# A second output group in seven products in a two-layer streaming encoder, with other times for its operand sums and another queue for some transfers

## The chip, the core and the metric

The kernel runs on one core of a Trainium2 chip, in one launch. TensorE (PE in the profile) multiplies, VectorE (DVE) and ScalarE (ACT) work elementwise, GpSimd (POOL) here only issues transfers, and SyncE (SP) issues most of the others. The engines run side by side. Each takes its own instructions strictly in the order in which they were written, and an instruction that waits for a semaphore holds up everything behind it on its engine. The metric is the device time of the whole program in microseconds (us), lower is better.

## The reference

Two layers over x (1024 tokens, 2048 features, float32), then a final RMSNorm:

```python
for l in range(DEPTH):                                   # DEPTH = 2
    h = _rmsnorm(x, norm_gain[l])
    proj = jnp.einsum('bsd,de->bse', h, w_in[l])         # 2048 -> 4352
    q, k, v, g_attn, x_rnn, g_rnn = jnp.split(proj, splits, axis=-1)
    attn = _swa_sink_attention(q, k, v, sinks[l], cos, sin)
    xc = _causal_conv(x_rnn, conv_w[l], conv_b[l])
    rnn = _rg_lru(xc, w_rgate[l], b_rgate[l], w_igate[l], b_igate[l], lru_param[l])
    mixed = jnp.concatenate([attn * jax.nn.silu(g_attn), rnn * jax.nn.silu(g_rnn)], axis=-1)
    x = x + jnp.einsum('bse,ed->bsd', mixed, w_out[l])   # 2048 -> 2048
return _rmsnorm(x, final_gain)
```

`_rg_lru` multiplies the convolved `xc` by two block-diagonal gate matrices (a sigmoid each) and runs a linear recurrence over the tokens.

## The kernel before

**Halves, layers, groups, slots.** The tokens are worked in two halves of 512 (h = 0, 1), each through both layers (l = 0, 1). Below, (h, l) names such a pass. A pass has 25 weight groups of 256 output columns: 17 of the input projection (group 0 to 16) and 8 of the output projection (`PG` = 17, so groups 17 to 24). Each group has 8 slots, so a pass has 200 slots, s = 0 to 199, and group g starts at slot 8g. Every engine's program is written as one loop over the slots, and the tables of numbers (`T_AT`, `R0`, `G0`, `MS` and others) say in which slot an engine does what. So these tables set the order of instructions on an engine, while semaphores set the time.

**Products in three parts.** A float32 product is made of three matmuls on fp32r parts, high by high, high by low and low by high. ScalarE casts the high part of each weight unit (L942) and VectorE subtracts for the low part (L1344). A unit of weights is 128 x 512, 256 KB, and has 12 matmuls. SyncE loads unit u + 6 when unit u is done (`RING` = 6), and ScalarE and VectorE split unit u + 3 in the slot of unit u (`AHEAD` = 3).

**Seven products.** A plain group has 8 units, 96 matmuls of 512 columns (L719). For the groups in `SEVEN`, half of the group's units are done as a 2 x 2 block product with seven multiplications in place of eight: 4 plain units (48 matmuls of 512 columns, L719) and 7 units of half the tokens (84 matmuls of 256 columns, L740). Four of the seven are "lead" units, done in the slots of the group before, and three are "late" ones. In the output projection the groups 19 to 24 are done so, and 19 to 23 in the last pass. The seven products need sums of weight blocks, which GpSimd builds ahead in DRAM by copying and accumulating transfers (`weight_sums`, L631 and L637), in batches of one or two groups, and sums of operand blocks, which the core builds in SBUF.

**Operand sums.** For each of four pairs of `mixed` tiles, VectorE makes four sums (`operand_sums`, L1381 to L1384, 128 x 256 each) in slot `T_AT`[n], ScalarE casts them in the next slot (`xsum_cut_hi`, L950, 128 x 1024) and VectorE subtracts for the low part, also in the next slot (`operand_sums_lo`, L1390). In the output projection `T_AT` is (126, 128, 136, 143). The results lie over buffers whose contents are done with: `q`, the end of `mixed`.

**The gates of the recurrence.** For each of 8 tiles j of `x_rnn`, from slot `R0`[j] on (48, 56, 64, 72, 88, 96, 104, 112): VectorE does the convolution's taps in slots R0 + 1 and R0 + 2 (L1604 to L1609), ScalarE casts in R0 + 3 (L1129), VectorE makes the low part of `xcut` in R0 + 4 (`conv_lo`, L1621, two instructions), and in R0 + 5 TensorE multiplies it by the gate matrix (`gate`, L867). That matmul stands in TensorE's order between units of weights. For the last tile these are the slots 112 to 117.

**Who loads what.** SyncE's queue carries the weights, and between them the residual `x` that comes back into SBUF (slots 127, 129, to 141), the kept `x` of pass (1, 1) (slots 1 to 4), the finished half (four stores of 1 MB in pass (1, 0), slots 22, 30, 38 and 46) and the next half's input (slots 148 and 196 of pass (0, 1)). `OPENS` says at which batch GpSimd waits for which slot before it goes on.

## Time and profile before

| what | value |
|---|---|
| median of 3 runs | 2288.71 us (2285.85 to 2288.94) |
| the profiled execution | 2291.39 us, span 2289.6 us |
| TensorE | 2278.3 us busy, 14446 matmuls, granted clock 0.999 |
| VectorE, ScalarE busy | 1567.5 us (68%), 1313.7 us (57%) |
| weights `wall<-in_w`, from issue to landing | 494 transfers of 256 KB, median 2.8 us |
| DRAM traffic | 222 GB/s over the span |

The span is the time from the first to the last instruction of the profiled execution; what lies around it is 1.8 us. Times in rows are counted from the span's start. A pass lasts some 570 us: slot 0 of (0, 1), (1, 0) and (1, 1) lies at about 578, 1149 and 1715 us.

### The profile page before, as it was taken

How to read it: one execution, taken by the hardware profiler on the slowest of the kernel's cores; microseconds unless marked ns; L12 is line 12 of the kernel's file. 1: busy time of each engine (PE TensorE's matmuls, PEld its weight loads, DVE VectorE, ACT ScalarE, POOL GpSimd, SP SyncE). 2: the span in 40 equal slices, each digit the busy share in tenths (PEclk: the TensorE clock that was granted, in tenths of full speed). 3: DMA queues.
4: the chain of work that ended last, by engine and by line, in shares of the span. 5: the costliest groups of instructions: out<-in, count | busy, mean ns of one | idle time of the engine just before them, and what ended most of it. 6: DMA issues, size and time to landing. Idle time of an engine off the chain costs nothing.

```text
span 2289.6 us, 38210 instructions
## 1 busy us (share of the span) xinstructions
PE 2278.3 (100%) x14446; PEld 1940.8 (85%) x14446; DVE 1567.5 (68%) x2594; ACT 1313.7 (57%) x2536; POOL 84.7 (4%) x138
## 2 busy tenths in 40 slices
PE   9999999999999999999999999999999999999998
PEld 7878888899888888889987888888988888888898
DVE  7658878656546876856677777686568468778555
ACT  6558666444445867645665576663446557566444
POOL 0110000000111000000010000000001100000000
PEclk9999999999999999999999999999999999999999
DMA  8988777544788877644476466664447746666444
GB/s 246 240 247 264 240 243 237 157 134 143 198 243 235 261 236 239 213 142 139 138 231 182 158 206 195 219 190 147 139 134 255 194 134 198 205 201 199 139 134 152
DMA packets 173271, 447.01 MB, mean 195 GB/s; under 512 B 20768, under 2 KB 25120, under 8 KB 167200
## 3 DMA queue, kind: packets, MB, share of 16 engines
q1 hardware_dynamic: 165744, 381.56, 52.3%
q0 software_dynamic: 6912, 62.92, 11.6%
q8 instruction: 114, 1.87, 0.3%
q14 instruction: 69, 0.57, 0.1%
q10 hardware_dynamic: 432, 0.10, 0.0%
HBM read 365.85 MB, written 141.56 MB: 222 GB/s over the span
## 4 chain that ended last, share of the span: by engine, by line
PE 95%; DMA 2%; DVE 2%; ACT 1%; issue 0%; POOL 0%; DVEq 0%; ACTq 0%; POOLq 0%
PE proj L719 71%; PE proj L740 18%; DMA wall<-in_w 2%; PE ps_at L848 2%; PE ps_at L823 1%; PE ps_at L867 1%; PE proj L759 1%; DMA wall<-in_blocks 0%; DVE wcut L1344 0%; ACT wcut L942 0%; ACT gy L1048 0%; PE proj L786 0%; PE ps_at L674 0%; DVE mixed L1828 0%; DVE rstd L1457 0%
## 5 line engine op out<-in xcount | busy, mean ns | idle before, releaser
L719 PE MATMUL proj<-operand,wcut 128*128 128x512 f32 x7512 | 1747.9, 391 | 3.5 <-DVE gy L1476 2.2
L719 PEld LDWEIGHTS proj<-operand,wcut 128*128 128x128 f32 x7512 | 1400.9, 188 | 302.6 <-issue 8.6
L1344 DVE TENSOR_TENSOR wcut<-wall,wcut 128x512 fp32r<-128x512 f32 x799 | 549.9, 688 | 548.0 <-ACT wcut L942 541.2
L942 ACT ACTIVATE wcut<-wall 128x512 fp32r<-128x512 f32 x798 | 501.7, 629 | 605.2 <-DMA wall<-in_w 326.4
L740 PEld LDWEIGHTS proj<-operand,wcut 128*128 128x128 f32 x1476 | 187.8, 191 | 6.5
L740 PE MATMUL proj<-operand,wcut 128*128 128x256 f32 x1476 | 189.8, 283 | 0.0
L740 PE MATMUL proj<-xsum_out,wcut 128*128 128x256 f32 x1104 | 136.8, 283 | 0.0
L740 PEld LDWEIGHTS proj<-xsum_out,wcut 128*128 128x128 f32 x1104 | 134.9, 192 | 0.6
L740 PE MATMUL proj<-xsum_in,wcut 128*128 128x256 f32 x864 | 111.8, 284 | 0.0
L740 PEld LDWEIGHTS proj<-xsum_in,wcut 128*128 128x128 f32 x864 | 107.9, 191 | 3.5 <-issue 1.7
L1048 ACT ACTIVATE gy<-proj 32x512 f32<-32x512 f32 x144 | 85.0, 590 | 15.5 <-PE proj L719 8.7
L1100 ACT ACTIVATE prob<-ps_at,stat 128x128 f32<-128x128 f32 x256 | 90.3, 367 | 0.7
L1139 ACT ACTIVATE sqr<-ps_at,pars 64x512 f32<-64x512 f32 x64 | 43.8, 685 | 59.0 <-PE ps_at L867 58.5
L1113 ACT ACTIVATE mixed<-ps_at 64x256 f32<-64x256 f32 x128 | 48.6, 380 | 42.6 <-PE ps_at L848 38.6
L1005 ACT ACTIVATE sqr<-x 128x512 f32<-128x512 f32 x62 | 37.0, 635 | 55.9 <-DVE x L1654 55.9
L1654 DVE TENSOR_TENSOR x<-proj,x 128x512 f32<-128x512 f32 x62 | 39.9, 686 | 39.7 <-PE proj L719 39.6
L631 POOL DMA_DIRECT2D weight_sums<-in_blocks x32 | 16.1, 511 | 1353.3 <-PE proj L719 1353.1
L1439 DVE TENSOR_TENSOR acc<-acc,sqr 128x512 f32<-128x512 f32 x80 | 55.2, 690 | 4.9 <-ACT sqr L1005 0.2
L637 POOL DMA_DIRECT2D weight_sums<-in_blocks x64 | 51.0, 861 | 178.9 <-DMA weight_sums<-weight_sums 97.1
L1100 ACT ACTIVATION_READ_ACCUMULATOR prob<-ps_at,stat 128x1 f32 x256 | 52.8, 206 | 0.0
L1539 DVE TENSOR_TENSOR gy<-proj,rstd 128x512 f32<-128x512 f32 x56 | 38.5, 687 | 18.9 <-PE proj L719 18.3
L1607 DVE SCALAR_TENSOR_TENSOR xc<-xr,pars,xc 128x512 f32<-128x512 f32 x64 | 47.9, 749 | 1.4
(186 smaller groups left out, 1734.2 us busy)
## 6 DMA issues: line engine op xcount, KB each, us to landing
wall<-in_w SPq DMA_DIRECT2D x494, 256.0 KB, 2.8
weight_cuts<-wcut SPq DMA_DIRECT2D x126, 512.0 KB, 4.0
wcut<-weight_cuts SPq DMA_DIRECT2D x126, 512.0 KB, 4.1
weight_sums<-in_blocks POOLq DMA_DIRECT2D x84, 512.0 KB, 6.5
wall<-weight_sums SPq DMA_DIRECT2D x164, 256.0 KB, 2.7
wall<-in_blocks SPq DMA_DIRECT2D x141, 256.0 KB, 2.8
weight_sums<-weight_sums POOLq DMA_DIRECT2D x28, 512.0 KB, 5.0
x<-in_xt SPq DMA_DIRECT2D x16, 512.0 KB, 3.7
```

What stands on the lines that cost most here:

```text
L637: pool.dma_start(sums[SUMS[to], l, g:g + size].rearrange("g r e -> (g r) e"), blocks[WHOLE[what], l, g:g + size].rearrange("g r e -> (g r) ...
L719: last = pe.matmul(bank_of(l, 2 * g + m)[:, :], wcut[:, n % RING, a, c:c + P], operand[:, k, b, :], start=(i == 0 and k == 0), stop=(k == ...
L740: last = pe.matmul(bank_of(l, 2 * g + m)[:, HT * half:HT * half + HT], wcut[:, n % RING, a, P * i:P * i + P], src, start=(kind == "lead" a ...
L848: last = pe.matmul(ps_v[HD * i:HD * i + HD, t, :, :], vkey[kv][rows, 2 * c + b, :], probT[rows, :, i, :, SB * b:SB * b + SB], start=b == 0 ...
L942: act.activation(wcut[:, u % RING, 0, :], wall[:, u % RING, 1, :], ACT.Copy).then_inc(w_hi, 1)
L1048: act.activation(gy[dst:dst + 32, 1, :], bank_of(l, tile)[src:src + 32, :], ACT.Copy).then_inc(shift_done, 1)
L1100: act.activation(prob[:, odd, i, pair, :], ps_s[:, odd, i, pair, :], ACT.Exp, scale=HD ** -0.5, bias=stat[:, 1, odd, i, pair:pair + 1], ac ...
L1113: act.activation(mixed[HD * odd:HD * odd + HD, TPK * kv:TPK * kv + TPK, t0:t0 + CH], ps_v[HD * i:HD * i + HD, :, odd, :], ACT.Copy).then_i ...
L1139: act.activation(r_in[a:a + HD, :], ps_at[a:a + HD, 3, :], ACT.Tanh, scale=0.5, bias=pars[a:a + HD, l, C_BR + j:C_BR + j + 1]).then_inc(r_ ...
L1344: dve.tensor_tensor(wcut[:, u % RING, 1, :], wall[:, u % RING, 1, :], wcut[:, u % RING, 0, :].bitcast(F32), ALU.subtract).then_inc(w_lo, 1)
L1439: ins = dve.tensor_tensor(acc[:, :], acc[:, :], sqr[:, k % 2, :], ALU.add)
L1607: mark(dve.scalar_tensor_tensor(xc[:, :], src, wc, xc[:, :], ALU.mult, ALU.add))
```

## The change

- **`SEVEN`** begins at `PG + 1`: group 18 is done in seven products too, in all four passes.
- **`T_AT`** of the output projection is (113, 115, 127, 135), in the order of pairs (0, 1, 3, 2). Pair 3's sums now lie over `prob` and `probT`, and only pair 2 waits for the low parts of `mixed`. The identity matrix that the end needs moves from `probT` to `kboth`.
- **Batches of weight sums**: the output projection has 7 groups a layer instead of 6, so there are 18 batches instead of 16. GpSimd does them in stretches of 5, 5, 1, 2, 1 and 4 (before: 5, 6, 2 and 3). In the stretch of pass (1, 0), slot 4, the second batch has one group where it had two.
- **Queues**: `x` coming back, `x` kept, the stores of the finished half and the next half's input are issued by ScalarE, at the end of its slot's work, with the waits that they had; the second part of the next input moves from slot 196 to slot 199.
- The last residual waits for the `x` tiles that come back.

```diff
-SEVEN = {(h, l): (*IN_SEVEN[h, l], *range(PG + 2, PG + (7 if (h, l) == (LAST, DEPTH - 1) else 8)))
+SEVEN = {(h, l): (*IN_SEVEN[h, l], *range(PG + 1, PG + (7 if (h, l) == (LAST, DEPTH - 1) else 8)))
...
-T_AT = {(h, l, "out"): (126, 128, 136, 143) for h in range(HALVES) for l in range(DEPTH)}
+T_AT = {(h, l, "out"): (113, 115, 127, 135) for h in range(HALVES) for l in range(DEPTH)}
...
-T_ORDER = {(h, l, "out"): (0, 1, 2, 3) for h in range(HALVES) for l in range(DEPTH)}
+T_ORDER = {(h, l, "out"): (0, 1, 3, 2) for h in range(HALVES) for l in range(DEPTH)}
...
-OPENS = {5: (0, 1, 1), 11: (1, 0, 4), 13: (1, 1, 8)}
+OPENS = {5: (0, 1, 1), 10: (0, 1, 128), 11: (1, 0, 4), 13: (1, 0, 128), 14: (1, 1, 9)}
...
-        idn = probT[:, 0, 0, 0, :]
+        idn = kboth[:, 0, 0:P]
...
-        t_at = {"out": [(q_end if i < 2 else mixed_end) - (2 - i % 2) * t_size for i in range(NPAIR)]}
+        t_at = {"out": [q_end - 2 * t_size, q_end - t_size, mixed_end - 2 * t_size, prob_at]}
...
-                                sp_.dma_start(out[h - 1, :, a:b, :], x[:, a:b, :]).then_inc(stored[a // 4], 16)
...
-                        if l == 1 and s == O0 + (OG - 1) * UPG + 4 and h < LAST:
...
+                                act.wait_ge(scaled, (h - 1) * KT + b)
+                                act.dma_start(out[h - 1, :, a:b, :], x[:, a:b, :]).then_inc(stored[a // 4], 16)
...
+                        if l == 1 and s == O0 + (OG - 1) * UPG + 7 and h < LAST:
...
-                if i >= 2:
-                    dve.wait_ge(op_lo, at_op(h, l, 1, AT + RT // 2 * (i - 1) - 1))
+                if i == 2:
+                    dve.wait_ge(op_lo, at_op(h, l, 1, AT + RT // 2 - 1))
+                if i == 3:
+                    dve.wait_ge(pt_done, per_layer(h, l, NP, NP))
```

VectorE in pass (0, 0), slots 113 to 116, before. The rows `wcut` are weight splits, `sqr` and `mu` belong to the recurrence's tile 6, `xc` is the convolution of tile 7, `gy` and `mixed` are output gates, and the last row is the `xcut` that TensorE's gate matmul in slot 117 reads:

```order
L1344 TENSOR_TENSOR wcut<-wall,wcut 128x512
L1607 SCALAR_TENSOR_TENSOR xc<-xr,pars,xc 128x512
L1609 SCALAR_TENSOR_TENSOR xc<-xr,pars,xc 128x512
L1539 TENSOR_TENSOR gy<-proj,rstd 128x512
L1544 SCALAR_TENSOR_TENSOR gy<-gt,gy 128x512
L1556 TENSOR_TENSOR mixed<-mixed,gy 128x512
L1344 TENSOR_TENSOR wcut<-wall,wcut 128x512
L1637 SCALAR_TENSOR_TENSOR mu<-sqr,mu 128x512
L1614 TENSOR_TENSOR gwcut<-gw,gwcut 128x2x128
L1344 TENSOR_TENSOR wcut<-wall,wcut 128x512
L1621 TENSOR_TENSOR xcut<-xc,xcut 64x512 x2
```

The same place in the changed program, from slot 115 on (L1354 is the weight split, L1633 the `xcut`):

```order
L1354 TENSOR_TENSOR wcut<-wall,wcut 128x512
L1393 TENSOR_TENSOR xraw_out_59<-mixed 128x256
L1394 TENSOR_TENSOR xraw_out_59<-mixed,xraw_out_59 128x256
L1395 TENSOR_TENSOR xraw_out_59<-mixed 128x256
L1396 TENSOR_TENSOR xraw_out_59<-mixed,xraw_out_59 128x256
L1649 SCALAR_TENSOR_TENSOR mu<-sqr,mu 128x512
L1626 TENSOR_TENSOR gwcut<-gw,gwcut 128x2x128
L1354 TENSOR_TENSOR wcut<-wall,wcut 128x512
L1402 TENSOR_TENSOR xsum_out_51<-xraw_out_59,xsum_out_51 128x1024
L1633 TENSOR_TENSOR xcut<-xc,xcut 64x512 x2
```

Pair 1's four sums and its low part now stand ahead of the `xcut`; pair 0's stand the same way in slots 113 and 114. In all four passes the order here is this one, but for the places of the weight splits.

TensorE where the seven products of the output projection begin, pass (0, 0), before:

```order
L867 MATMUL ps_at<-xcut,gwcut 128x512 x2
L719 MATMUL proj<-operand,wcut 128x512 x348
L740 MATMUL proj<-operand,wcut 128x256 x12
L719 MATMUL proj<-operand,wcut 128x512 x12
L740 MATMUL proj<-xsum_out_50,wcut 128x256 x3
```

and now:

```order
L832 MATMUL ps_at<-xcut,gwcut 128x512 x2
L684 MATMUL proj<-operand,wcut 128x512 x252
L705 MATMUL proj<-operand,wcut 128x256 x12
L684 MATMUL proj<-operand,wcut 128x512 x12
L705 MATMUL proj<-xsum_out_50,wcut 128x256 x3
```

The first lead unit comes one group, 96 matmuls of 512 columns, earlier: in slot 140 instead of slot 148.

## Rows read from the trace of the kernel before

**Rows 1.** The page: busy us (share of span); granted clock in 40 slices.
```profile
PE 2278.3 (100%) x14446; PEld 1940.8 (85%) x14446; DVE 1567.5 (68%) x2594; ACT 1313.7 (57%) x2536; POOL 84.7 (4%) x138
...
PEclk9999999999999999999999999999999999999999
```

**Rows 2.** Timeline, PE, pass (0, 0): start us, us, engine, line, what, count.
```profile
460.88 8.35 PE L719 MATMUL proj<-operand,wcut 128*128 128x512 f32 x36
...
481.88 8.35 PE L719 MATMUL proj<-operand,wcut 128*128 128x512 f32 x36
...
570.06 16.52 PE L719 MATMUL proj<-operand,wcut 128*128 128x512 f32 x72
586.42 0.62 PE L801 MATMUL ps_at<-xcut,ones_r 128*128 128x512 f32 x2
```

**Rows 3.** Timeline, PE weight load, gate of tile 5, pass (0, 0).
```profile
311.73 0.30 PEld L867 LDWEIGHTS ps_at<-xcut,gwcut 128*128 128x128 f32 x2 [0.39 <-DVE xcut L1621]
```

**Rows 4.** By tile `xsum_out`: count, ns min/median/max; timeline, DVE, slot 128.
```profile
L950 ACT ACTIVATE xsum_out<-xraw_out x16: 1060/1062/1063, 382.9 to 2126.8; 128x1024 fp32r<-128x1024 f32 x16
L1390 DVE TENSOR_TENSOR xsum_out<-xraw_out,xsum_out x16: 1224/1226/1227, 384.1 to 2130.6; 128x1024 fp32r<-128x1024 f32 x16
...
386.18 0.42 DVE L1381 TENSOR_TENSOR xraw_out<-mixed 128x256 f32<-128x256 f32 x1
...
387.90 0.68 DVE L1539 TENSOR_TENSOR gy<-proj,rstd 128x512 f32<-128x512 f32 x1
```

**Rows 5.** Timeline, DVE and PE, pass (0, 0), slots 113 to 117.
```profile
344.69 0.69 DVE L1344 TENSOR_TENSOR wcut<-wall,wcut 128x512 fp32r<-128x512 f32 x1 [1.84 <-ACT wcut L942]
345.42 0.49 DVE L1627 TENSOR_SCALAR sqr<-sqr,decay 128x512 f32<-128x512 f32 x1
...
354.40 1.40 DVE L1621 TENSOR_TENSOR xcut<-xc,xcut 64x512 fp32r<-64x512 f32 x2
...
358.72 0.62 PE L867 MATMUL ps_at<-xcut,gwcut 128*128 128x512 f32 x2
```

**Rows 6.** The same of pass (0, 1).
```profile
916.15 0.48 DVE L1627 TENSOR_SCALAR sqr<-sqr,decay 128x512 f32<-128x512 f32 x1
...
925.13 1.40 DVE L1621 TENSOR_TENSOR xcut<-xc,xcut 64x512 fp32r<-64x512 f32 x2
...
929.45 0.62 PE L867 MATMUL ps_at<-xcut,gwcut 128*128 128x512 f32 x2
```

**Rows 7.** The same of pass (1, 0).
```profile
1492.38 0.69 DVE L1344 TENSOR_TENSOR wcut<-wall,wcut 128x512 fp32r<-128x512 f32 x1 [2.60 <-ACT wcut L942]
...
1498.87 1.41 DVE L1621 TENSOR_TENSOR xcut<-xc,xcut 64x512 fp32r<-64x512 f32 x2
...
1502.90 0.63 PE L867 MATMUL ps_at<-xcut,gwcut 128*128 128x512 f32 x2
```

**Rows 8.** The same of pass (1, 1).
```profile
2053.07 0.69 DVE L1344 TENSOR_TENSOR wcut<-wall,wcut 128x512 fp32r<-128x512 f32 x1 [1.68 <-ACT wcut L942]
...
2059.57 1.40 DVE L1621 TENSOR_TENSOR xcut<-xc,xcut 64x512 fp32r<-64x512 f32 x2
...
2064.51 0.63 PE L867 MATMUL ps_at<-xcut,gwcut 128*128 128x512 f32 x2
```

**Rows 9.** Timelines PE, ACT; stretches (clock, DMA share, GB/s last); landings: pass (1, 0).
```profile
1217.14 7.08 PE L719 MATMUL proj<-operand,wcut 128*128 128x512 f32 x23 [1.81 <-DVE gy L1476]
...
1210.23 0.63 ACT L942 ACTIVATE wcut<-wall 128x512 fp32r<-128x512 f32 x1 [4.56 <-DMA wall<-in_w]
...
1190.00:1214.00 24.00, 24.00 (x107) 19.89 (x106) 15.75 (x29) 11.02 (x19) 4.29 (x7) 1.00 0.89 249
...
1217.50:1221.00 3.50, 3.50 (x10) 2.73 (x9) 3.34 (x7) 3.37 (x6) 0.00 (x0) 0.51 0.96 259
...
wall<-in_w SPq DMA_DIRECT2D x10, 256.0 KB, 6.1
```

**Rows 10.** Stretch, pass (0, 1), slots 136 to 143.
```profile
979.00:1001.00 22.00, 22.00 (x99) 18.22 (x98) 15.15 (x25) 9.49 (x14) 0.00 (x0) 1.00 0.33 97
```

## What the change will do to the time

> **What bounds the kernel now.** I read the page's busy times first: TensorE is busy for 2278.3 of 2289.6 us, at the full clock [rows 1]. So the span is the sum of what TensorE does, plus some 11 us in which it does nothing. A change can gain only by giving TensorE less work or by removing one of its few waits, and whatever makes TensorE wait is paid in full. VectorE and ScalarE are idle for a third of the span and more, and that says nothing here: what counts is how late each result comes relative to the TensorE instruction that reads it. So I next read the timeline of TensorE for the price of its work [rows 2], and then, place by place, VectorE's timeline beside it [rows 5 to 8]. The last thing is the one long wait of TensorE, in pass (1, 0) [rows 9].
>
> **Term 1, the products.** A group in seven products repeats every 481.88 - 460.88 = 21.00 us [rows 2]. Plain units: 72 matmuls of 512 columns take 586.42 - 570.06 = 16.36 us, 0.227 us each, so a plain group of 96 takes 21.8 us. Each group that changes over saves 0.8 us, and the four of them 3.2 us: **-3.2**. The saving is small because 84 matmuls of 256 columns stand in for 48 of 512 and these cost more than half as much.
>
> The Trainium skill, page "TensorE: Matmul & The Clock Gate", section "Back-to-back issue gap", gives a warm gap of about N/2.4 + 2.5 ns. An estimate from that page would be 48 x 215.8 - 84 x 109.2 ns = 1.2 us a group and 4.7 us in all. The rows show 227 ns where it has 216, so the trace disagrees, and the sum goes by the rows.
>
> **Term 2, what the new group asks of the other engines.** It adds 3 weight units a pass, each a cast and a subtraction of about 0.7 us, and some short additions, in slots 136 to 151. VectorE is busy for 15.15 us and ScalarE for 9.49 us of 22 in slots 136 to 143 [rows 10], and two of the operand sums leave this stretch. I price it at nothing. The cover is that idle third; without it each 0.7 us would count.
>
> **Term 3, the operand sums in slots 113 to 116.** This is where I expect most of the change. The order shows that the sums of pairs 0 and 1 and their low parts now stand on VectorE ahead of the `xcut` of tile 7, which TensorE's gate matmul in slot 117 reads. What they cost: four sums from 386.18 to 387.90, so 1.7 to 1.8 us, and 1.23 us for the low part [rows 4]. For two pairs that is 2 x (1.8 + 1.23) = 6.1 us.
>
> What cover is there? In pass (0, 0) VectorE waits for ScalarE's cast until 344.69, and from 345.42 to 355.80 it is busy without a gap; the `xcut` ends at 354.40 + 1.40 = 355.80 and the gate matmul starts at 358.72 [rows 5]. The cover is 2.9 us. VectorE cannot begin sooner, since its first split there waits for ScalarE, and the sums stand behind that split. So `xcut` would end at 361.9, and TensorE would stand still for 6.1 - 2.9 = 3.2 us and about 0.1 more for the wait. Pass (0, 1) has the same distances: busy from 916.15, `xcut` at 926.53, gate at 929.45 [rows 6]. That TensorE waits at just such a gate when `xcut` is late is seen already in the trace of before, by 0.39 us at tile 5 [rows 3].
>
> In the second half VectorE has a gap of 2.60 us ahead of the split at 1492.38 [rows 7] and of 1.68 us ahead of the one at 2053.07 [rows 8], both until ScalarE has cast a weight that lands late. These gaps take up the sums of pair 0. Behind them come the low part of pair 0, which waits about 0.3 us for ScalarE's cast of 1.06 us [rows 4], then pair 1: 1.55 + 1.8 + 1.23 = 4.6 us. The covers are 1502.90 - 1500.28 = 2.6 us and 2064.51 - 2060.97 = 3.5 us, so 2.1 and 1.2 us of waiting with 0.1 for the wait. Together: 3.3 + 3.3 + 2.1 + 1.2, **+9.9**.
>
> After each of these waits TensorE is later by what it waited, so VectorE's backlog relative to it is about 3 us, and I see nothing behind the gate with less cover than that.
>
> **Term 4, the clock.** In pass (1, 0) TensorE waits 1.81 us at 1217.14, and in the 3.5 us behind it the granted clock is 0.51, the lower of its two levels, 1.2 GHz [rows 9]. At half speed 3.5 us lose 1.7 us. I expect the same after the two waits of 3.3 us, which are longer than that one: 2 x 1.7, **+3.4**. The wait of 2.1 us may or may not bring it, and I leave it out of the sum.
>
> **Term 5, GpSimd's transfers.** The wait at 1217.14 goes back to late weights. Between 1190 and 1214 the DMA engines are 0.89 busy and the weight loads of 1190 to 1220 take a median of 6.1 us to land; ScalarE stands until 1210.23 [rows 9], and everything behind on ScalarE and VectorE, the evacuation of the query tile in the end, is late. In the changed program the second batch of this stretch has one group for two, so the transfers that meet these loads are half as large. TensorE's wait there is short, and the queue in front of it was held for 4.56 us, so a landing that is 2 us sooner would remove it. I take it as gone, with what the clock lost behind it: 1.8 + 1.7, **-3.5**. The other bound is 0, if the landings stay as they are.
>
> The two new stretches, at slot 128 of (0, 1) and of (1, 0), have room in the first (DMA share 0.33 [rows 10]). In the second the returning `x` is under way too. There VectorE and ScalarE are late at worst by such a landing as above, and I take 0, with up to +3 for the range.
>
> **Term 6, the queues.** ScalarE gets 41 issues. I bound one from both sides by 0 and by the 0.6 us of a cast of 512 columns. At most one or two fall in a slot, on an engine that is idle for 43% of the time, so 0 to +1 in all, and I take 0. The waits move too: behind ScalarE's wait for the scaled tiles in slots 22, 30, 38 and 46 stand its weight casts, and VectorE waits for those. VectorE scales these tiles two slots earlier, which is the cover. SyncE loses waits that stood in front of weight loads, but those loads leave as soon as a unit is done, six units ahead, so nothing is gained. The second part of the next input is asked for three slots later, and it is needed in slot 4 of the next pass and later, so it stays covered.
>
> The Trainium skill, page "DMA: Bandwidth & Descriptors", section "Issuing engines are not separate DMA queues", says that all issuing engines share the same 16 DMA engines, and that another issuer saves only issue time. By it the move would bring no bandwidth, which leaves the 0 of this term as it is.
>
> **Sum.** -3.2 + 9.9 + 3.4 - 3.5 = +6.6 us. Against the profiled execution that is a span of 2296.2 us and a time of 2298.0 us. That execution, with 2291.4 us, lies 2.7 us above the median of the runs, so for the median I add the same 6.6 to 2288.7: **2295.3 us**, 0.29% slower.
>
> **The rivals.**
>
> *Waits, but at the full clock.* The three longest waits cost what they last and no more. Then the sum is -3.2 + 9.9 - 3.5 = +3.2, 2291.9 us. For it: the clock stands at 9, full, in all 40 slices [rows 1], although TensorE waits some 11 us in all, so short waits leave it alone. Against it: the one wait of comparable length did bring it down.
>
> *VectorE is in time after all: faster.* The gate matmul waits for nothing if the added 6.1 us on VectorE lie ahead of its slot-113 split, or if the real addition on the way is under the cover, 2.9 us. Then only terms 1 and 5 are left: 2288.7 - 6.7 = 2282.0 us, or 2285.5 us if term 5 does not come. What speaks for it is the gaps in the second half, which take up one of the pairs. What speaks against it is 10 us without a gap in the first half. The point from which it decides is 2.9 us of delay.
>
> *Crowded transfers.* The new stretches meet the returning `x`, and the wait at 1217 stays. Then the waits of term 3 are there, plus up to 3 us: 2288.7 - 3.2 + 13.3 + 3 = 2301.8 us. For it: the DMA share was 0.89 where batches, weights and other traffic met. Against it: in slots 128 to 143 a low part of weights has more room than in slots 16 to 24.
>
> *The sums of weights are not ready.* With two more batches and other stretches a seven-product unit could wait for GpSimd. But by the table of openings the tightest batch, for group 9 of pass (1, 1), is opened in slot 9 and first used in slot 68, 59 slots of some 2.7 us later. I give it no price and no chance of its own.
>
> **How the numbers follow.** A change under 0.2%, 4.6 us, cannot be told from none, so "same" reaches from 2284.1 to 2293.3 us. The forecast gets 0.50, with its own range of 2293.3 to 2300 us (the bounds: term 5 at 0 adds 3.5, a third fall of the clock 1.7, one less takes 1.7). The full clock gets 0.17, "same". VectorE in time gets 0.16, of which 0.12 is faster and 0.04 same. Crowded transfers get 0.17, slower. That makes 0.12 faster, 0.21 same, 0.67 slower. The range reaches from 2283.5 to 2303.5 us: it leaves out half of the fast case and the top of the crowded one.
>
> **What would show each step.** In the trace of after: groups 18 to 24 of each pass at 21.0 us each (term 1). An idle row of TensorE ahead of the gate of tile 7, released by `xcut`, of 3.3, 3.3, 2.1 and 1.2 us in the four passes (term 3), with `xcut` ending 6.1 us later relative to VectorE's first split there in the first half. Two stretches of lower clock at about 362 and 932 us (term 4). No wait of TensorE near slot 24 of pass (1, 0), and weights landing there in less than 6.1 us (term 5). No new wait in slots 128 to 152 (terms 2 and 5). The forecast is wrong if the gates of tile 7 start on time, or if TensorE waits in a place that is not named here.

## The result, and the profile after the change

| | before | changed |
|---|---|---|
| median of 6 runs each | 2288.31 us | 2296.30 us |
| lowest to highest | 2285.85 to 2289.28 | 2295.51 to 2300.56 |
| profiled execution, its span | 2291.4, 2289.6 us | 2296.0, 2294.2 us |

The ratio is 1.0039, with a 95% interval of 1.0029 to 1.005. The medians differ by 8.0 us, the changed kernel being the slower; the ratio would give 8.9 us. For the runs below too, the difference of the medians and the recorded ratio can be 1 to 3 us apart. Forecast were 2295.3 us. The two profiled executions differ by only 4.6 us, because the one of before held the wait of [rows 9], which comes up again below.

The page of the changed kernel, as in [rows 1] (busy us, share of the span, instructions):

```profile
PE 2276.8 (99%) x14590; PEld 1946.1 (85%) x14590; DVE 1581.8 (69%) x2622; ACT 1324.0 (58%) x2556; POOL 95.2 (4%) x154
...
PEclk9999999999999999999999999999999999999999
```

TensorE is busy for 1.5 us less, although it works through two stretches at the lower clock, and the span, 2294.2 us, is 4.6 us longer, so it now stands idle for 17.4 us where it was 11.3. The digits of the clock are the same, since stretches of a few us are lost in slices of 57 us. The list of TensorE's waits names where it stands (engine, tile and line, who was waited for: us in total, times, longest us):

```profile
PE ps_at L832 <- DVE xcut L1633: 7.6, 5, 2.8
PE proj L684 <- DVE wcut L1354: 1.5, 1, 1.5
...
PE proj L705 <- DVE proj L1420: 0.9, 1, 0.9
```

The first row is the gate, the place that was forecast (four of its five waits are at tile 7). The other two are in a place that was forecast to be free of waits. The timeline of TensorE at the gates of tile 7, all four passes, answers to [rows 5] to [rows 8] (start, duration, then in brackets the idle time before it and its releaser):

```profile
359.71 1.15 PE L832 MATMUL ps_at<-xcut,gwcut 128*128 128x512 f32 x2 [2.81 <-DVE xcut L1633]
...
933.17 1.17 PE L832 MATMUL ps_at<-xcut,gwcut 128*128 128x512 f32 x2 [2.81 <-DVE xcut L1633]
...
1507.68 0.74 PE L832 MATMUL ps_at<-xcut,gwcut 128*128 128x512 f32 x2 [0.76 <-DVE xcut L1633]
...
2069.29 0.74 PE L832 MATMUL ps_at<-xcut,gwcut 128*128 128x512 f32 x2 [0.82 <-DVE xcut L1633]
```

VectorE in front of the first of them, pass (0, 0), from its split in slot 113 on:

```profile
342.72 0.69 DVE L1354 TENSOR_TENSOR wcut<-wall,wcut 128x512 fp32r<-128x512 f32 x1 [1.84 <-ACT wcut L907]
343.44 0.43 DVE L1393 TENSOR_TENSOR xraw_out<-mixed 128x256 f32<-128x256 f32 x1
...
348.38 1.23 DVE L1402 TENSOR_TENSOR xsum_out<-xraw_out,xsum_out 128x1024 fp32r<-128x1024 f32 x1
...
356.99 1.22 DVE L1402 TENSOR_TENSOR xsum_out<-xraw_out,xsum_out 128x1024 fp32r<-128x1024 f32 x1
358.25 1.41 DVE L1633 TENSOR_TENSOR xcut<-xc,xcut 64x512 fp32r<-64x512 f32 x2
```

From the start of the split to the end of the `xcut` it takes 16.9 us, in [rows 5] 355.80 - 344.69 = 11.1 us: 5.8 us more, where the sums were priced at 6.1.

The granted clock behind the first two gates and behind the last two, as in [rows 9] (stretch, length, busy us of PE, PEld, DVE, ACT and POOL, clock, DMA share, GB/s):

```profile
359.70:363.20 3.50, 3.49 (x8) 2.74 (x9) 3.40 (x5) 2.24 (x3) 0.00 (x0) 0.52 0.28 110
933.10:936.60 3.50, 3.43 (x8) 2.75 (x9) 3.37 (x6) 2.21 (x4) 0.00 (x0) 0.52 0.20 83
1507.00:1510.50 3.50, 2.82 (x18) 2.60 (x19) 3.40 (x6) 2.31 (x3) 0.00 (x0) 1.00 0.85 286
2069.00:2072.50 3.50, 3.21 (x20) 2.90 (x21) 3.40 (x6) 1.98 (x3) 0.00 (x0) 1.00 0.83 269
```

In the 3.5 us behind each of the two waits of 2.8 us the granted clock is 0.52: the clock is at its lower level, 1.2 GHz, for 3.4 us, and behind the short ones it stays at the full one.

Two groups in seven products at the start of the output projection, timeline of TensorE in pass (0, 0), answering to [rows 2]. The first lead unit of the new group stands at 424.96, and from 441.80 on the pattern repeats:

```profile
441.80 8.35 PE L684 MATMUL proj<-operand,wcut 128*128 128x512 f32 x36
...
462.80 8.35 PE L684 MATMUL proj<-operand,wcut 128*128 128x512 f32 x36
```

It repeats every 21.00 us, as before. Slot by slot, the time between the starts of the same two matmuls of TensorE, changed kernel less before, in us:

| slots | (0, 0) | (0, 1) | (1, 0) | (1, 1) |
|---|---|---|---|---|
| 2 to 56 | -1.9 | -1.2 | -3.8 | 0.0 |
| 112 to 120, the gate | +4.65 | +4.65 | +0.83 | +1.08 |
| 136 to 152, the new group | -0.8 | +2.2 | -0.8 | -0.8 |

The +4.65 are a wait of about 3.1 and a loss by the clock of about 1.55. The -3.8 are the wait at 1217 and the slow stretch behind it, which aren't there. The -1.9 and -1.2 in the first row are short waits of the first trace of before; the kernel in which only the sums move, below, is without 2.2 us of them in (0, 0) too. The +2.2 are a surprise: the group saves 0.8, but 2.9 us of waiting come with it. ScalarE's timeline in that place (ACTq are transfers that it issues):

```profile
1021.55 0.82 ACTq L1146 DMA_DIRECT2D mixed<-in_xt  x2
1022.40 1.42 ACTq L1148 DMA_DIRECT2D mixed<-in_xt  x3
1023.87 0.63 ACT L907 ACTIVATE wcut<-wall 128x512 fp32r<-128x512 f32 x1 [2.34 <-DMA wall<-in_blocks]
1030.86 0.63 ACT L907 ACTIVATE wcut<-wall 128x512 fp32r<-128x512 f32 x1 [6.36 <-DMA wall<-in_w]
```

and TensorE's there:

```profile
1032.34 3.02 PE L684 MATMUL proj<-operand,wcut 128*128 128x512 f32 x12 [1.54 <-DVE wcut L1354]
1036.30 3.14 PE L705 MATMUL proj<-operand,wcut 128*128 128x256 f32 x24 [0.95 <-DVE proj L1420]
```

ScalarE asks for the first 2 MB of the next half's input in one go, then waits 6.36 us for a weight. The transfers of 1010 to 1036 us (tile, queue, count, KB each, median us from issue to landing) show who is late:

```profile
mixed<-in_xt ACTq DMA_DIRECT2D x3, 512.0 KB, 8.5
wall<-in_w SPq DMA_DIRECT2D x5, 256.0 KB, 7.1
```

How long such a load may take is set by when TensorE reads the unit, and the new group makes that time shorter. The load of the unit that TensorE reads at 1032.34 is issued at 1023.63, and without the wait TensorE would read it right behind the row of matmuls below, at some 1030.6:

```profile
1023.63 0.33 SPq L516 DMA_DIRECT2D wall<-in_w  x1
...
1024.87 5.92 PE L705 MATMUL proj<-xsum_out,wcut 128*128 128x256 f32 x48
```

That is 7.0 us, since five units of half the tokens stand in a row there. In the kernel before, where plain units stand between them, the shortest such distance in this place is 1023.27 - 1014.97 = 8.3 us:

```profile
1014.97 1.77 SPq L515 DMA_DIRECT2D wall<-in_w  x2
...
1023.27 5.63 PE L719 MATMUL proj<-operand,wcut 128*128 128x512 f32 x24
```

### The profile page after: what moved, and what is told of

Its sections match the earlier page's. It is cut to its first block, busy times and chain, and to the rows that moved or that the text cites. A ratio compares the mean times of both kernels' runs of the same rounds, so it can differ in the third digit from the quotient of the medians.

```text
span 2294.2 us, 38624 instructions
## 1 busy us (share of the span) xinstructions
PE 2276.8 (99%) x14590; PEld 1946.1 (85%) x14590; DVE 1581.8 (69%) x2622; ACT 1324.0 (58%) x2556; POOL 95.2 (4%) x154
## 4 chain that ended last, share of the span: by engine, by line
PE 93%; DVE 3%; DMA 2%; ACT 1%; issue 1%; DVEq 0%; POOL 0%; ACTq 0%; POOLq 0%
PE proj L684 69%; PE proj L705 19%; PE ps_at L813 2%; PE ps_at L832 1%; PE ps_at L788 1%; DMA wall<-in_w 1%; PE proj L724 1%; DVE wcut L1354 1%; DMA wall<-in_blocks 0%; ACT wcut L907 0%; DVE xcut L1633 0%; DMA wall<-weight_sums 0%; DVE xsum_out L1402 0%; DVE xc L1619 0%; PE proj L751 0%
## 5 line engine op out<-in xcount | busy, mean ns | idle before, releaser
L684 PE MATMUL proj<-operand,wcut 128*128 128x512 f32 x7320 | 1705.4, 391 | 1.5 <-DVE wcut L1354 1.5
L684 PEld LDWEIGHTS proj<-operand,wcut 128*128 128x128 f32 x7320 | 1365.3, 188 | 291.8 <-issue 8.8
L1354 DVE TENSOR_TENSOR wcut<-wall,wcut 128x512 fp32r<-128x512 f32 x811 | 558.5, 689 | 550.1 <-ACT wcut L907 543.0
L907 ACT ACTIVATE wcut<-wall 128x512 fp32r<-128x512 f32 x810 | 509.3, 629 | 596.2 <-DMA wall<-in_w 306.4
L705 PEld LDWEIGHTS proj<-operand,wcut 128*128 128x128 f32 x1620 | 206.0, 191 | 8.4 <-DVE proj L1420 1.4
L705 PE MATMUL proj<-operand,wcut 128*128 128x256 f32 x1620 | 208.4, 283 | 0.9 <-DVE proj L1420 0.9
L705 PE MATMUL proj<-xsum_out,wcut 128*128 128x256 f32 x1296 | 160.5, 283 | 0.0
L705 PEld LDWEIGHTS proj<-xsum_out,wcut 128*128 128x128 f32 x1296 | 158.2, 192 | 0.6
L596 POOL DMA_DIRECT2D weight_sums<-in_blocks x36 | 18.2, 512 | 1356.5 <-PE proj L684 1356.1
L602 POOL DMA_DIRECT2D weight_sums<-in_blocks x72 | 57.7, 860 | 191.4 <-DMA weight_sums<-weight_sums 103.6
L1551 DVE TENSOR_TENSOR gy<-proj,rstd 128x512 f32<-128x512 f32 x56 | 38.5, 687 | 15.5 <-PE proj L684 14.9
L832 PE MATMUL ps_at<-xcut,gwcut 128*128 128x512 f32 x128 | 41.5, 406 | 7.6 <-DVE xcut L1633 7.6
```

The lines of the kernel that those rows point to most:

```text
L602: pool.dma_start(sums[SUMS[to], l, g:g + size].rearrange("g r e -> (g r) e"), blocks[WHOLE[what], l, g:g + size].rearrange("g r e -> (g r) ...
L684: last = pe.matmul(bank_of(l, 2 * g + m)[:, :], wcut[:, n % RING, a, c:c + P], operand[:, k, b, :], start=(i == 0 and k == 0), stop=(k == ...
L705: last = pe.matmul(bank_of(l, 2 * g + m)[:, HT * half:HT * half + HT], wcut[:, n % RING, a, P * i:P * i + P], src, start=(kind == "lead" a ...
L832: last = pe.matmul(ps_g, gwcut[:, part, a, :], xcut[:, part, :], start=a == 0, stop=a == 1)
L907: act.activation(wcut[:, u % RING, 0, :], wall[:, u % RING, 1, :], ACT.Copy).then_inc(w_hi, 1)
L1354: dve.tensor_tensor(wcut[:, u % RING, 1, :], wall[:, u % RING, 1, :], wcut[:, u % RING, 0, :].bitcast(F32), ALU.subtract).then_inc(w_lo, 1)
```

## The experiments

Theory A was that of the prediction: what makes the kernel slower is that the operand sums of pairs 0 and 1 stand ahead of `xcut`, and it costs what goes beyond the cover of 2.9 us, plus the clock. Theory B, the rival, was that the other edits (the seven products, GpSimd's batches, the queues) have a good part in it. All edits are of the changed kernel unless the text says otherwise. The kernels ran on several chips; each was compared with before on its own chip.

**The sums behind the gate**, the rest of the change as it is:

```diff
-T_AT = {(h, l, "out"): (113, 115, 127, 135) for h in range(HALVES) for l in range(DEPTH)}
+T_AT = {(h, l, "out"): (118, 123, 127, 135) for h in range(HALVES) for l in range(DEPTH)}
```

> The changed kernel with the sums of pairs 0 and 1 in slots 118 and 123 instead of 113 and 115, so behind the xcut of tile 7; all else as changed. Theory (the sums ahead of xcut make TensorE wait): the four waits at the gates of tile 7 (3.2, 3.2, 0.9 and 1.0 us in the changed kernel) and both stretches of low clock go, 11.2 us by the four passes' slots 112 to 120 (4.65 + 4.65 + 0.83 + 1.08), so 2296.3 - 11.2 = 2285 us. Rival (the backlog only moves and holds up TensorE later, at the evacuations or weights): 2290 us or more, with new waits in slots 118 to 128. The wait of about 2.9 us near slot 148 of pass (0, 1) stays by both.

Measured: 2286.49 us (10 runs), before 2287.75 (13 runs), ratio 0.9993 [0.9983, 1.0002], so not told from before. The gate starts behind the matmul before it without a gap:

```profile
349.77 10.82 PE L684 MATMUL proj<-operand,wcut 128*128 128x512 f32 x47
360.43 0.62 PE L832 MATMUL ps_at<-xcut,gwcut 128*128 128x512 f32 x2
```

So this one line takes back 9.3 us (8.0 slower before, 1.3 faster now, each against its own before), and the rest of the change is no loss. What stays is a wait of 2.19 us for a weight split in the place near slot 148 of pass (0, 1). Theory B falls, except there. This trace also has a wait of 1.66 us at the first gate of pass (0, 0), at 162.89, where the changed kernel has 0.37; waits of this size come and go between executions.

**The sums ahead of the gate, alone**, in the kernel before:

```diff
-T_AT = {(h, l, "out"): (126, 128, 136, 143) for h in range(HALVES) for l in range(DEPTH)}
+T_AT = {(h, l, "out"): (113, 115, 136, 143) for h in range(HALVES) for l in range(DEPTH)}
```

> The kernel before with only the sums of pairs 0 and 1 moved, from slots 126 and 128 to 113 and 115. Theory (this move alone makes the loss): 2288.3 + 11.2 = 2299.5 us, waits of 3.2, 3.2, 0.9 and 1.0 us at the gates of tile 7, clock down for 3.4 us after the first two. Rival (the loss needs the new group or GpSimd's new stretches): within 2 us of 2288.3.

Measured: 2300.59 us (4 runs, 2298.83 to 2301.80), ratio 1.0049 [1.0034, 1.0064], 12.8 us slower by the medians. The profiled execution has the same wait, but behind it the full clock:

```profile
360.97 0.73 PE L867 MATMUL ps_at<-xcut,gwcut 128*128 128x512 f32 x2 [2.81 <-DVE xcut L1621]
...
934.71 0.74 PE L867 MATMUL ps_at<-xcut,gwcut 128*128 128x512 f32 x2 [2.82 <-DVE xcut L1621]
```

```profile
360.70:364.20 3.50, 3.23 (x14) 2.70 (x15) 3.37 (x6) 2.65 (x4) 0.00 (x0) 1.00 0.30 119
934.50:938.00 3.50, 3.29 (x14) 2.72 (x15) 3.36 (x6) 2.64 (x4) 0.00 (x0) 1.00 0.33 132
```

Its steps over the gate are 3.06 and 3.10 us longer than before, against 4.65 in the changed kernel. The difference, some 1.6 us, is the price of one fall of the clock. The profiled execution is the fastest of the four, 2298.83 us; the other three have a mean clock of 0.998, not 1.0. So the fall does not come with every such wait, and the three mean clocks suggest that it comes with most. The steps over the gates of the second half are 2.06 and 1.53 us longer, near the 2.1 and 1.2 of the prediction.

**One pair ahead**, the dose:

```diff
-T_AT = {(h, l, "out"): (113, 115, 127, 135) for h in range(HALVES) for l in range(DEPTH)}
+T_AT = {(h, l, "out"): (113, 118, 127, 135) for h in range(HALVES) for l in range(DEPTH)}
```

> The changed kernel with pair 0's sums left in slot 113 and pair 1's in slot 118: half of the work ahead of xcut. Theory (a cover of 2.9 us that has to be used up first): 1.8 + 1.2 = 3.0 us more on VectorE against 2.9 us of cover, so waits of 0.1 to 0.3 us at the gates of tile 7 in the first half, none in the second, no low clock, 2287 us. Rival (the cost goes with the work that is put ahead): half of the loss, 2286.5 + 5.5 = 2292 us.

Measured: 2286.77 us (10 runs, 2284.48 to 2291.32), ratio 1.0002 [0.9992, 1.0011]. The gate again:

```profile
349.79 7.19 PE L684 MATMUL proj<-operand,wcut 128*128 128x512 f32 x31
356.82 0.73 PE L832 MATMUL ps_at<-xcut,gwcut 128*128 128x512 f32 x2
```

Half the work costs not half the time but next to nothing: the steps over the gates differ by 0.08, 0.09, -0.20 and 0.93 us from before. 3 us of VectorE's work vanish in a cover of 2.9, and the next 3 us cost 3. That is the threshold that the covers of [rows 5] and [rows 6] gave. Only in pass (1, 1) a rest of 0.9 stays, and most of it isn't that of these sums: TensorE waits there for a cast of ScalarE,

```profile
2063.30 0.74 PE L832 MATMUL ps_at<-xcut,gwcut 128*128 128x512 f32 x2 [0.67 <-ACT vfeat L1106]
```

and with all sums behind the gate the same step was 0.5 us longer than before too.

**Before, once more**, to see whether the wait at 1217 belongs to the program:

> The kernel before, unchanged, for a second trace of it. Question: is the wait of 1.8 us near slot 24 of pass (1, 0), with the low clock behind it, in every run of it? Theory (it is, and the smaller batch removes it): it shows again, span 2289 to 2290 us. Rival (it comes in some executions alone, so the median of before has nothing of it to give back): not there, span 2285 to 2287 us.

One execution: 2289.51 us, span 2287.7. The list of TensorE's waits begins:

```profile
PE proj L740 <- DVE proj L1408: 1.2, 1, 1.2
```

and its longest in the timeline:

```profile
1030.23 3.13 PE L740 MATMUL proj<-operand,wcut 128*128 128x256 f32 x24 [1.21 <-DVE proj L1408]
```

The wait of [rows 9] is not there, and the two steps over that place are 3.4 us shorter than in the first trace (-1.83 and -1.54), as they are in the changed kernel (-2.21 and -1.60). The same program, not changed at all, gains what term 5 ascribed to GpSimd's smaller batch. The weights from `in_w` between 1189 and 1219 us take a median of 5.1 us to land here and 3.4 in the changed kernel. The other runs let this be taken further. In the six traces with the batch of two groups (two of before, four of experiments) that median is 4.5 to 6.1 us, in the six with one group 3.1 to 3.7, whichever engine issues the other transfers: the smaller batch does help the loads. But TensorE waits there in only two of the first six, 1.81 us in the first trace and 1.05 us, at the full clock, with only the queues moved:

```profile
1214.00 11.18 PE L684 MATMUL proj<-operand,wcut 128*128 128x512 f32 x48 [1.05 <-DVE gy L1488]
```

and in none of the other six. So, by an estimate from these six, (1.8 + 1.7 + 1.05) / 6, the batch is worth some 0.8 us on average, not 3.5. And 1.2 us of waiting at 1030 show that before is already tight where the next input comes in.

**The next input in four parts**, with the sums behind the gate, as in the first experiment:

```diff
-T_AT = {(h, l, "out"): (113, 115, 127, 135) for h in range(HALVES) for l in range(DEPTH)}
+T_AT = {(h, l, "out"): (118, 123, 127, 135) for h in range(HALVES) for l in range(DEPTH)}
...
-                        if l == 1 and s == O0 + 12 and h < LAST:
-                            act.wait_ge(op_lo, at_op(h, 1, 1, KT - 1))
-                            act.wait_ge(xsum_done, at_t(h, 1, "out", NPAIR - 1))
-                            for i in range(KT // 4):
+                        for i in range(KT // 4):
+                            if l == 1 and s == O0 + 12 + 4 * i and h < LAST:
+                                if i == 0:
+                                    act.wait_ge(op_lo, at_op(h, 1, 1, KT - 1))
+                                    act.wait_ge(xsum_done, at_t(h, 1, "out", NPAIR - 1))
```

> The changed kernel with the sums of pairs 0 and 1 in slots 118 and 123, and with the first part of the next input (2 MB) issued in four steps, in slots 148, 152, 156 and 160 of pass (0, 1), not all in slot 148. Theory (the 2 MB burst delays the weights there): the wait near slot 148 of pass (0, 1), 2.4 us in the run with the sums behind, goes, and 2286.5 - 2.4 = 2284 us, 0.16% under the kernel before. Rival (the shorter lead of the weights does it without a burst): the wait stays, 2286.5 us.

Measured: 2283.64 us (11 runs, 2282.34 to 2286.87), before 2287.52 (27 runs), ratio 0.998 [0.9971, 0.9989]: faster than both kernels, by 0.2% against before. ScalarE's timeline:

```profile
1011.97 0.82 ACTq L1146 DMA_DIRECT2D mixed<-in_xt  x2
...
1017.17 0.63 ACT L907 ACTIVATE wcut<-wall 128x512 fp32r<-128x512 f32 x1 [2.55 <-DMA wall<-in_w]
...
1026.08 0.33 ACTq L1148 DMA_DIRECT2D mixed<-in_xt  x1
```

The longest wait for a weight there is 2.55 us instead of 6.36, TensorE waits for none, and its step over slots 144 to 152 is as short as in the passes that load no input. The transfers of 1000 to 1045 us:

```profile
wall<-in_w SPq DMA_DIRECT2D x9, 256.0 KB, 2.7
...
mixed<-in_xt ACTq DMA_DIRECT2D x2, 512.0 KB, 4.0
```

So the wait needs the burst. Against the first experiment its removal is worth 2.6 us (3.9 faster than before, not 1.3), with some 2 us of interval on either side of each of the two; the traces have 2.2 us of waiting in the one and none in the other. The burst alone isn't all of it: in the five kernels and executions that have it without the new group, TensorE waits 0, 1.2, 0.4, 1.0 and 0 us there.

**The same without the new group**, to price term 1:

```diff
-SEVEN = {(h, l): (*IN_SEVEN[h, l], *range(PG + 1, PG + (7 if (h, l) == (LAST, DEPTH - 1) else 8)))
+SEVEN = {(h, l): (*IN_SEVEN[h, l], *range(PG + 2, PG + (7 if (h, l) == (LAST, DEPTH - 1) else 8)))
...
-OPENS = {5: (0, 1, 1), 10: (0, 1, 128), 11: (1, 0, 4), 13: (1, 0, 128), 14: (1, 1, 9)}
+OPENS = {5: (0, 1, 1), 11: (1, 0, 4), 13: (1, 1, 8)}
```

> The run e5_spread with group 18 plain again and GpSimd's batches and stretches as before; sums, queues and spread as there. It prices the products of the change by themselves. Theory (0.8 us a group, and nothing else in the way): 3.2 us more than e5_spread, 2287.3 us. Rival (the extra units and batches cost as much as the products save): within 1 us of e5_spread.

Measured: 2287.98 us (11 runs), ratio 1.0000 [0.9991, 1.0009]. With the group 4.3 us less; by the traces it is 0.8 us a group and 3.2 in all. Each of the two ratios carries an interval of 2 us to either side, so 4.3 and 3.2 don't contradict each other.

**The transfers issued by SyncE again**, the sums ahead of the gate as in the changed kernel. The diff is cut to the part for the next input; the kept half, the residual and the finished tiles went back the same way:

```diff
+                        if l == 1 and s == O0 + 12 and h < LAST:
+                            sp_.wait_ge(op_lo, at_op(h, 1, 1, KT - 1))
+                            sp_.wait_ge(xsum_done, at_t(h, 1, "out", NPAIR - 1))
+                            for i in range(KT // 4):
+                                x_load(h + 1, i)
...
-                        if l == 1 and s == O0 + 12 and h < LAST:
-                            act.wait_ge(op_lo, at_op(h, 1, 1, KT - 1))
-                            act.wait_ge(xsum_done, at_t(h, 1, "out", NPAIR - 1))
-                            for i in range(KT // 4):
-                                x_next(h + 1, i)
```

> The changed kernel with the residual, the kept x, the finished half and the next input issued by SyncE as in the kernel before; products, sums and batches as changed. Question: whose is the wait near slot 148 of pass (0, 1), where TensorE loses 2.8 us and ScalarE waits 6.4 us for a weight? Theory (the next input, 2 MB asked for by ScalarE on a queue of its own, 2 to 3 slots ahead of TensorE, crowds the weights): the wait goes or shrinks under 1 us, 2293.5 us. Rival (with 12 units where there were 8, the weights' lead is shorter in time, whoever issues the input): the wait stays at 2 us or more, 2296 us.

Measured: 2300.36 us (4 runs, 2297.50 to 2301.87), ratio 1.0044 [1.0027, 1.0061] to its own before, 2287.75 us. I had expected the wait near slot 148 to go. It stays:

```profile
1041.00 10.06 PE L720 MATMUL proj<-operand,wcut 128*128 128x512 f32 x36 [2.37 <-DVE wcut L1345]
```

So the wait does not depend on which engine asks for the input: it is 2.37 us here and 1.54 + 0.95 us in the changed kernel. The Trainium skill, page "DMA: Bandwidth & Descriptors", section "Issuing engines are not separate DMA queues", has it that transfers started by different engines run on the same 16 DMA engines and interleave there; the traces agree. By the medians this kernel is 12.6 us above before where the changed one is 8.0, by the ratios 10.1 and 8.9, and the two intervals overlap, so it isn't sure that it is slower than the changed one. Its profiled execution, the slowest of the four, has a span 5.9 us longer. Some 3.9 of these come from a wait of 2.28 us at the attention's matmul with a fall of the clock behind it, and 1.2 from the place of the wait of 2.37, which has a fall behind it too. Behind the first of the two gates, at 363.50, the clock does not fall, behind the second it does:

```profile
150.92 2.02 PE L849 MATMUL ps_at<-probT,mixed 32*64 32x128 f32 x64 [2.28 <-ACT prob L1101]
```

```profile
1041.80:1045.30 3.50, 3.50 (x10) 2.73 (x9) 1.59 (x3) 3.44 (x7) 0.00 (x0) 0.51 0.02 8
151.00:154.50 3.50, 3.50 (x68) 2.88 (x69) 3.29 (x7) 2.46 (x7) 0.79 (x1) 0.52 0.71 84
363.50:367.00 3.50, 3.50 (x15) 2.91 (x16) 3.40 (x5) 2.65 (x3) 0.00 (x0) 1.00 0.24 94
935.80:939.30 3.50, 3.50 (x10) 2.69 (x9) 3.40 (x5) 3.05 (x4) 0.00 (x0) 0.53 0.38 153
```

Two runs were to tell whether the queues cost or gain something by themselves.

**The queues back, with the sums behind the gate** (the two edits above together):

> The changed kernel with the transfers back on SyncE and the sums of pairs 0 and 1 in slots 118 and 123: e1_sums_behind (2286.5 us) but for the queues. Theory (in e3_queues_back the wait near slot 148 of pass (0, 1) was 2.5 us and brought the low clock, 1.7 us, which it did not in the changed kernel): the wait is of 2.5 us again, so 2286.5 to 2290 us, by whether the clock falls. Rival (SyncE's queue delays weights in many places): over 2290 us, with waits in slots 127 to 141 or in pass (1, 0) too.

Measured: 2287.35 us (10 runs), ratio 0.9999 [0.9989, 1.0009]; with ScalarE's queue and the same sums it was 0.9993. The wait at 1028 is there too, with 2.00 us and the full clock behind it:

```profile
1028.85 6.40 PE L720 MATMUL proj<-operand,wcut 128*128 128x512 f32 x27 [2.00 <-DVE wcut L1345]
```

**Only the queues and buffers moved**, group and sums as before. To the changed kernel it is:

```diff
-SEVEN = {(h, l): (*IN_SEVEN[h, l], *range(PG + 1, PG + (7 if (h, l) == (LAST, DEPTH - 1) else 8)))
+SEVEN = {(h, l): (*IN_SEVEN[h, l], *range(PG + 2, PG + (7 if (h, l) == (LAST, DEPTH - 1) else 8)))
...
-T_AT = {(h, l, "out"): (113, 115, 127, 135) for h in range(HALVES) for l in range(DEPTH)}
+T_AT = {(h, l, "out"): (126, 128, 136, 143) for h in range(HALVES) for l in range(DEPTH)}
...
-OPENS = {5: (0, 1, 1), 10: (0, 1, 128), 11: (1, 0, 4), 13: (1, 0, 128), 14: (1, 1, 9)}
+OPENS = {5: (0, 1, 1), 11: (1, 0, 4), 13: (1, 1, 8)}
```

> The kernel before with only the queues moved (and the buffers of pairs 2 and 3 as in the changed kernel): products, GpSimd's batches and the slots 126, 128, 136 and 143 of the sums as before. Theory (the move is worth nothing by itself, as the prediction priced it; the 4.1 us between the changed kernel and e3_queues_back come of two SyncE jobs meeting in slot 148 where group 18's weights have a short lead): 2287.5 us, within 1.5 us. Rival (the queue is worth its 4 us anywhere): 2283.5 us.

Measured: 2288.05 us (10 runs), before 2288.2 (19 runs), ratio 0.9999 [0.9988, 1.0009]. The move of the queues is worth nothing that these runs can tell, within 2 us, as term 6 had it. Neither run repeats what the kernel with the queues put back and the sums ahead seemed to cost more, nor its wait of 2.28 us.

**The changed kernel without its new group**, the sums still ahead of the gate (the edits of `SEVEN` and `OPENS` alone):

> The changed kernel with group 18 plain again and GpSimd's batches and stretches as before; the sums stay in slots 113 and 115, the queues with ScalarE. Theory: the gate waits stay (11 us in all with the clock), 3.2 us of products come back, and the wait near slot 148 of pass (0, 1) shrinks to under 1 us, since the weights have their old lead: 2296.3 + 3.2 - 2 = 2297.5 us. Rival (the wait near slot 148 is the input's alone): it stays at over 2 us, 2299.5 us.

Measured: 2302.39 us (4 runs, 2301.16 to 2304.16), ratio 1.0066 [1.0052, 1.008], and so higher than either expectation: 14.9 us above its own before, 6.9 more than the changed kernel, where the products give 3 to 4. In its trace the waits at the first two gates are the known ones, and the clock falls behind both. Behind the first it stays down for 6.8 us, twice as long as elsewhere:

```profile
362.02 1.22 PE L832 MATMUL ps_at<-xcut,gwcut 128*128 128x512 f32 x2 [2.81 <-DVE xcut L1633]
...
937.70 0.92 PE L832 MATMUL ps_at<-xcut,gwcut 128*128 128x512 f32 x2 [2.81 <-DVE xcut L1633]
```

```profile
361.80:368.60 6.80, 6.58 (x17) 5.20 (x18) 6.26 (x10) 4.12 (x6) 0.00 (x0) 0.54 0.16 61
937.70:941.20 3.50, 3.50 (x9) 2.78 (x10) 3.40 (x5) 2.47 (x3) 0.00 (x0) 0.56 0.25 99
```

Its steps over slots 112 to 120 are 5.87, 4.68, 2.20 and 1.45 us longer than before, 14.2 in all, where the changed kernel has 11.2. That is the 3 us that are too many: 1.2 by the longer fall, 1.4 and 0.4 by longer waits in the second half. With the 0.5 us of the same kernel with its sums behind and the input spread it makes 14.7 of the 14.9 measured. Why the clock stayed down longer, and why the gates of the second half cost more here, stays open. On the question of slot 148: without the new group the wait there shrinks to 1.0 us, but doesn't go.

## Why the prediction was right in its total, and where it was not

The total came within 1 us, and the sign and the main place were right. That the total is so close is in part luck. Two terms were wrong, and both in the same direction: a gain of 3.5 us that the median doesn't have, and 2.9 us of waiting that wasn't forecast. What made up for them is that the sums ahead of the gate cost less in this kernel than forecast, 9.3 us by the medians for terms 3 and 4 together, not 13.3. Four kernels differ by one step each, and how much each lies above its own before makes a sum from medians: spread input, sums behind, no new group +0.5; with the group -3.9; with the input in one go as well -1.3; with the sums ahead as well, which is the changed kernel, +8.0. The steps are -4.3, +2.6 and +9.3, each with an interval of some 3 us to either side. The last is the lowest of four such prices: the sums moved alone cost 12.8, with the queues back 13.5, without the new group 14.4 (some of it by the input in one go). The forecast of 13.3 fits these three better than the kernel that it was made for.

- **Term 1, products, -3.2.** Right: 21.00 us a group, -0.8 in each pass; the two kernels that differ in it alone say -4.3, give or take some 3 us. The medians alone would let in the 4.7 us of the estimate that the prediction worked out from the Trainium skill, page "TensorE: Matmul & The Clock Gate", section "Back-to-back issue gap", as well; the traces, with 227 ns a matmul of 512 columns, keep to 3.2.
- **Term 2, the new group's work on the other engines, 0, and its part of slots 128 to 152.** Wrong in pass (0, 1): 2.9 us lost by waits near slot 148 in the trace, 2.6 by the medians. The prediction had named "no new wait in slots 128 to 152" as a sign and a wait in a place not named as a sign of being wrong, and by that sign it was wrong here. The prediction looked at how busy VectorE and ScalarE are in slots 136 to 143, and feared GpSimd's batch. What comes late is a weight, because, as the input in parts shows, the first 2 MB of the next input are asked for just where the new group puts five units of half the tokens in a row. The lead of six units is then 7.0 us in time, not 8.3. (The number of units isn't it: slots 144 to 151 have 11 where they had 12; it is slots 136 to 143 that have 12 for 8, before the input is asked for.) The prediction weighed only the second part of that input, by when it is needed, and never asked what the first part does to the weights beside it. [rows 10] could not show it either, since that stretch ends before the input is asked for.
- **Term 3, the sums ahead of `xcut`, +9.9.** The mechanism was right, as taking it away, doing it alone and doing half of it showed. Predicted were waits of 3.3, 3.3, 2.1 and 1.2 us, 9.9 in all. Measured are 3.1, 3.1, 0.8 and 1.1, so 8.1, and in the kernel with only this edit 3.1, 3.1, 2.1 and 1.5, so 9.8. The size that missed is that of pass (1, 0), and it differs between traces: 0.8, 2.1, 1.3 with the queues back and 2.2 without the new group. There the cover begins with a weight that lands late, [rows 7]; that this is the reason wasn't tested.
- **Term 4, the clock, +3.4.** Both falls were in the trace where they were forecast. The size was 1.55 us each (4.65 - 3.1), not 1.7. And it isn't certain: of two executions with equal waits one had two falls and the other none.
- **Term 5, GpSimd's smaller batch, -3.5.** Wrong for the median. The saving stands in the difference of the two first traces, but the same kernel, run once more, shows it too. That the smaller batch lets the loads land sooner was right (3.4 us, not 6.1). But of six traces without it TensorE waits there in only two, and the clock falls in only one. The wait at 1217 was a chance of the one profiled execution, which the prediction put 2.7 us above the median without drawing the conclusion: a correction for that execution was carried over to the median.
- **Term 6, the queues, 0.** Right, within the 2 us that two pairs of runs can tell.
- **Rivals.** "VectorE in time" fell by the rows at the gates. "At the full clock" described one execution of one kernel. "Crowded transfers" had the right kind of cause, a transfer in slots 128 to 152 that meets the weights, but named the returning `x`, not the next input.

Still open: what decides whether the clock falls behind a wait, and for how long, and why the gates of the second half cost 0.8 to 2.2 us and 1.1 to 1.6 us in different traces. The kernels without the new group and with the queues put back were slower than their parts in the traces by just such differences and by one early wait of 2.28 us, in one trace each; whether their other executions are the same wasn't seen.

## What to carry to other kernels

Where one engine bounds the time, price a block of work that moves on another engine by the distance between the next result it delays and the instruction that reads it: below that distance it is free, beyond it every us counts. Before a wait is booked as a gain, look for it in more than one other execution, and if the profiled one lies above the median, take it for chance until then. Where a stretch with a shorter lead for its weights meets a large load that could be asked for at any time, ask for the load in parts: that was the difference between no gain and the only gain found here.

## What the runs showed of the hardware

A wait of 1.8 to 2.8 us on TensorE is followed by 3.4 us at the lower clock in some executions and not in others. It fell behind the 1.81 us in the first trace of before, behind both waits of 2.81 us of the changed kernel, behind both without the new group, and behind 2.28, 2.37 and one of two of 2.81 us with the queues back. It stayed at the full level behind both waits of 2.81 us with only the sums moved, behind the other one of 2.81 with the queues back, and behind the waits of 2.19 and 2.00 us of the two kernels with the sums behind the gate. Once the lower clock lasted 6.8 us. A fall of the usual length cost 1.6 us.

A burst of 2 MB on one queue went with a median of 7.1 us for loads of 256 KB on another queue (5 loads), where such loads took 2.7 us with the burst in four parts (9 loads).

Weight loads beside GpSimd's copying and accumulating transfers took a median of 4.5 to 6.1 us with the larger batch in six traces and 3.1 to 3.7 us with the smaller one in six.
